# Gate and up of tiles 3 to 20 as a 2x2 block product of seven block products

## The chip, the cores and the metric

One NeuronCore of a Trainium2 chip runs the kernel. The metric is device time in microseconds (us) from one launch. Five engines work side by side, each in the order of its own program, and wait for each other by semaphores: TensorE (PE; its weight loads are listed as PEld), VectorE (DVE), ScalarE (ACT), GpSimd (POOL) and SyncE (SP), which issues the transfers of the weights.

## The reference, cut to what matters

Two layers of an encoder run over 576 tokens (512 of a prompt, 64 of a sample). Each layer holds two feed-forwards of this form, with d = 1024 and 2816 hidden channels:

```
def swiglu(x, w_gate, w_up, w_down):
    return (jax.nn.silu(x @ w_gate) * (x @ w_up)) @ w_down
...
    x = layer_norm(ALPHA * x + 0.5 * swiglu(x, lw['ffn1_gate'], lw['ffn1_up'], lw['ffn1_down']), g[0], b[0])
    mix, state = parallel_mixer(x, pos, a_past, rec[0], rec[1], rec[2], rec[3], rec[4], rec[5], lw)
    x = layer_norm(ALPHA * x + mix, g[1], b[1])
    x = layer_norm(ALPHA * x + cross_attention(x, mem_k, mem_v, lw['x_wq'], lw['x_wo']), g[2], b[2])
    x = layer_norm(ALPHA * x + 0.5 * swiglu(x, lw['ffn2_gate'], lw['ffn2_up'], lw['ffn2_down']), g[3], b[3])
```

## The kernel before

Tokens lie along the free axis, as two halves of 288; channels lie along the 128 partitions. Every operand of a large product is split into a high part (rounded to the type fp32r) and a low part (the rest), and a product is three matmuls: high by high, high by low, low by high (`passes`). Each matmul has 128 x 128 weights and 288 columns.

**Weights** come as a stream of 174 units per layer, each 128 x 8 x 128 floats (512 KB). SyncE writes unit n into place n % 3 of the ring `w_raw` (`RING = 3`); it issues unit n as soon as `unit_split` says that unit n - 3 has been split. GpSimd (`unit`) splits a unit into one of 12 slots: one whole-unit rounding (line 2135) and four subtractions of 256 columns (line 2142). It waits until the unit has landed and until TensorE is done with the slot's unit before (`unit_done`).

**A feed-forward** has 22 tiles of 128 hidden channels and 66 units. `head` does tiles 0 to 2 half by half of the tokens, while the norm before it is still being finished. Then the order, fixed in the stream and in the programs, is: gate and up of a tile (`proj` into the PSUM pairs A and B, 48 matmuls each), two units of `down` for the two hidden tiles before (96 matmuls into D0 and D1 by turns, eight output tiles), gate and up of the next tile, and so on. Such six units are called a half body here; a feed-forward has nine, most of them in a hardware loop. `tail` does tile 21 and the last two units of down by token halves, with the norm's sums of squares (`stats`) among them.

**Beside TensorE**, ScalarE takes silu of a gate tile from A (line 1099) and rounds the hidden tile to its high part (line 1103). VectorE multiplies by the up tile from B (line 1591), makes the hidden tile's low part (line 1595) and adds down's tiles into `y` (lines 1583 and 1609). At the end of a feed-forward ScalarE squares the tiles of `y`, GpSimd adds the squares (`squares_sum`, line 2175), and TensorE averages them over the partitions (`stats`, line 606). GpSimd's program splits the tail's units, then the first six units of the next stage, and then adds squares.

Of the kernel before, what the change touches and what calls it, by code (L numbers as in the profile page):

```python
# [74 lines left out]
SLOTS = 12  # L75
HEAD, TAIL, BODY = 6, 6, 12
BODIES = (FFN_UNITS - HEAD - TAIL - 6) // BODY
FFN_H = 6 + 2 + 4 * BODIES + 2


def slot_table():

    table = [(u + 6) % SLOTS for u in range(FFN_UNITS)]
    table += [i if i < HEAD else (i - HEAD) % 5 for i in range(MIX_UNITS + X_UNITS - 3)] + [HEAD - 1, 6, 7]
    table += [u % SLOTS for u in range(FFN_UNITS)]
    last = {s: u - UNITS for u, s in enumerate(table)}
    before = []
    for u, s in enumerate(table):
        before.append(last[s])
        last[s] = u  # L90
    return table, before


SLOT, BEFORE = slot_table()
for at_ in (0, FFN2_AT):
    for u_ in range(at_ + HEAD + 6, at_ + FFN_UNITS - TAIL):
        assert SLOT[u_] == SLOT[u_ - BODY] and BEFORE[u_] == u_ - BODY
# [16 lines left out]
    "act_step": 77, "stats_ready": 8, "stats_done": 16, "y_done": 64, "mean_sq": 8, "y_summed": 7, "gw_split": 1,  # L114
    "conv": 2, "rows": 1, "rowexp": 2, "c.sq": 2, "a.probs": 12, "a.pv": 10, "b.turned": 4, "b.sq": 2, "x.probs": 5,
    "x.pv": 3, "lam_ln": 1, "lam4": 1, "d.tanh": 2, "d.sqrt": 2, "d.out": 2, "rows_in": 1, "lf_ln": 1, "c.dT": 4,
    "c.abs": 4, "c.rstd": 2, "c.out": 2, "a.nmax": 12, "a.exp": 12, "b.rstd": 2, "b.out": 2, "xq1_hi": 1,
    "x.nmax": 5, "init": 0,
# [16 lines left out]
def build_program(nc, io, counts):  # L135
    made = {}
    with ExitStack() as ctx:
# [19 lines left out]
        w_raw = sb("w_raw", [P, RING, 8, P])  # L157
        w_0 = sb("w_0", [P, 5, 2, 8, P], F32R)
        T = [sb(f"scratch{i}", [P, XPW]) for i in range(6)]
# [5 lines left out]
        gw_raw = sb("gw_raw", [P, KT, 36])  # L165
        gw_hi = sb("gw_hi", [P, KT, 36], F32R)
        gw_lo = sb("gw_lo", [P, KT, 36], F32R)
        lru_w = sb("lru_w", [P, 4, P])
# [33 lines left out]
        with ExitStack() as s:  # L202

            w_6 = sb("w_6", [P, 2, 2, 8, P], F32R, scope=s)
            below_w_8 = sb("below_w_8", [P, 512], scope=s)
            w_8 = sb("w_8", [P, 4, 2, 8, P], F32R, scope=s)
            h_lo2 = sb("h_lo2", [P, 2, TOK], F32R, scope=s)
            below_w_5 = sb("below_w_5", [P, 656], scope=s)
            w_5 = sb("w_5", [P, 2, 8, P], F32R, scope=s)
            h_hi2 = sb("h_hi2", [P, 2, TOK], F32R, scope=s)  # L210
        with ExitStack() as s:
            beside_pa = sb("beside_pa", [P, 14 * TOK], scope=s)
            pt = sb("pt", [P, 2, 2, TP], scope=s)
# [24 lines left out]
        pad2 = sb("pad_s", [P, 7552])  # L238

        slots = [(w_0[:, i, 0], w_0[:, i, 1]) for i in range(5)] + [(w_5[:, 0], w_5[:, 1])]  # L240
        slots += [(w_6[:, i, 0], w_6[:, i, 1]) for i in range(2)] + [(w_8[:, i, 0], w_8[:, i, 1]) for i in range(4)]
# [68 lines left out]
        mean_sq = counted("mean_sq")  # L310
        mem_hi_done, mem_split = sem("mem_hi_done"), sem("mem_split")
# [19 lines left out]
        def inc(ins, c):  # L331
            c.n += 1
            ins.then_inc(c.sem, 1)


        @block.tensor
        def _(pe):
# [7 lines left out]
            with pe.Fori(0, DEPTH) as l:  # L345
# [126 lines left out]
                def tail(u, fi, j, h0, label):  # L472
# [3 lines left out]
                    pairs_read(A, B, D0, D1)  # L476
# [84 lines left out]

                def ffn(fi, u0, x_stage, h0, before, j):
# [1900 lines left out]
```

## Time and profile before

| what | value |
|---|---|
| runs | 2669.57, 2676.4 and 2677.67 us, median 2676.4 |
| span of the profiled execution | 2675.5 us |
| TensorE busy | 2556.2 us, 96% of the span, 18450 matmuls |
| GpSimd busy | 1542.6 us, 58% |
| VectorE busy | 1056.0 us, 39% |
| ScalarE busy | 583.9 us, 22% |
| transfers | 204 MB, 76 GB/s over the span |

The profiled execution's own time is its span, from its first to its last instruction. Busy times are averages over stages of different kinds: the four feed-forwards (each about 390 us with head and tail) and the mixers and cross attentions between them. Busy matmuls overlap in the trace, so their pace is read from a chain of many and not from the duration of one.

### The profile page before, as it was taken

The page shows a single profiled execution, that of the slowest core. Times are in us where ns is not written, and L with a number is a line of the kernel's source. Part 1 is how long each engine was busy: PE and PEld are TensorE (multiplying, and loading weights), DVE is VectorE, ACT ScalarE, POOL GpSimd, SP SyncE. Part 2 cuts the span into 40 slices and gives each one's busy share as a digit, 9 for nine tenths or more (in the row PEclk, how much of TensorE's full clock was granted, in tenths as well). Part 3 has the DMA queues.
Part 4 walks back from the last instruction along what each step waited for, and adds up shares of the span by engine and source line. Part 5 has one row for each costly group of instructions (what it writes and reads, how often), then busy time and mean ns, then how long its engine had stood idle before and what let it go on. Part 6 is the DMA issues. An engine that isn't in the chain of part 4 may idle for free.

```text
span 2675.5 us, 47942 instructions
## 1 busy us (share of the span) xinstructions
PE 2556.2 (96%) x18450; PEld 2444.5 (91%) x18450; DVE 1056.0 (39%) x1601; ACT 583.9 (22%) x1096; POOL 1542.6 (58%) x1877
## 2 busy tenths in 40 slices
PE   8999999999988899999999999999999879999997
PEld 7999999978767799999999999999787768999997
DVE  3222225654647622222422222256445575222224
ACT  2000004422315500000320000044223254000004
POOL 8866662733239686666486666626332588766641
PEclk9999999989979999999999999999889999999999
DMA  6322220212113132222132222202121121322201
GB/s 229 118 79 86 79 86 9 80 48 71 52 48 95 57 113 81 85 80 84 40 114 87 83 82 80 83 2 87 40 89 35 64 97 64 103 87 78 85 33 36
DMA packets 61099, 203.99 MB, mean 76 GB/s; under 512 B 6808, under 2 KB 13976, under 8 KB 60312
## 3 DMA queue, kind: packets, MB, share of 16 engines
q1 hardware_dynamic: 52288, 184.83, 21.3%
q10 hardware_dynamic: 8664, 17.17, 1.8%
q8 instruction: 96, 1.57, 0.2%
q14 instruction: 51, 0.42, 0.1%
HBM read 195.66 MB, written 7.88 MB: 76 GB/s over the span
## 4 chain that ended last, share of the span: by engine, by line
PE 84%; DVE 9%; POOL 3%; issue 3%; ACT 1%; DMA 0%; DVEq 0%; POOLq 0%; ACTq 0%
PE pairA L401 22%; PE pairD L401 20%; PE pairB L401 19%; PE pairD L410 8%; PE pairA L410 2%; PE pairB L410 2%; POOL scratch L2175 1%; PE pairD L671 1%; PE pairD L673 1%; POOL w L2142 1%; DVE prx L2098 1%; DVE scratch L1816 1%; DVE y L1634 1%; PE pairD L793 0%; PE pairB L828 0%
## 5 line engine op out<-in xcount | busy, mean ns | idle before, releaser
L2142 POOL TENSOR_TENSOR w<-w_raw,w 128x256 fp32r<-128x256 f32 x1372 | 1044.2, 792 | 28.6
L2135 POOL TENSOR_SCALAR w<-w_raw 128x1024 fp32r<-128x1024 f32 x343 | 365.3, 1065 | 808.3 <-issue 450.0
L401 PE MATMUL pairA<-x_hi,w 128*128 128x288 f32 x3136 | 570.3, 299 | 3.6 <-DVE scratch L1564 2.7
L401 PE MATMUL pairB<-x_hi,w 128*128 128x288 f32 x2752 | 497.1, 298 | 0.0
L401 PE MATMUL pairD<-h_hi,w 128*128 128x288 f32 x2688 | 481.0, 298 | 16.0 <-DVE kw L1906 6.3
L401 PEld LDWEIGHTS pairA<-x_hi,w 128*128 128x128 f32 x3136 | 473.9, 191 | 7.0 <-issue 6.1
L401 PEld LDWEIGHTS pairD<-h_hi,w 128*128 128x128 f32 x2688 | 403.8, 191 | 18.9 <-issue 8.4
L401 PEld LDWEIGHTS pairB<-x_hi,w 128*128 128x128 f32 x2752 | 413.9, 191 | 1.1 <-issue 0.2
L1609 DVE TENSOR_TENSOR y<-y,pairD 128x576 f32<-128x576 f32 x256 | 193.1, 754 | 561.6 <-PE pairD L401 561.6
L401 PE MATMUL pairA<-x_lo,w 128*128 128x288 f32 x1568 | 339.1, 298 | 0.0
L401 PE MATMUL pairB<-x_lo,w 128*128 128x288 f32 x1376 | 297.2, 298 | 0.0
L401 PE MATMUL pairD<-h_lo,w 128*128 128x288 f32 x1344 | 290.6, 298 | 0.0
L1103 ACT ACTIVATE h_hi<-scratch 128x576 fp32r<-128x576 f32 x72 | 49.4, 686 | 956.5 <-DVE scratch L1591 956.5
L401 PEld LDWEIGHTS pairA<-x_lo,w 128*128 128x128 f32 x1568 | 256.2, 191 | 0.0
L401 PEld LDWEIGHTS pairB<-x_lo,w 128*128 128x128 f32 x1376 | 223.7, 191 | 0.0
L401 PEld LDWEIGHTS pairD<-h_lo,w 128*128 128x128 f32 x1344 | 218.3, 190 | 0.0
L2175 POOL TENSOR_TENSOR scratch<-scratch 128x288 f32<-128x288 f32 x112 | 98.6, 880 | 192.9 <-ACT scratch L1120 188.9
L410 PE MATMUL pairD<-x_hi,w 128*128 128x288 f32 x832 | 175.7, 303 | 22.0 <-DVE w L1520 12.4
L1591 DVE SCALAR_TENSOR_TENSOR scratch<-scratch,pairB 128x576 f32<-128x576 f32 x72 | 54.0, 751 | 339.8 <-PE pairB L401 339.8
L410 PEld LDWEIGHTS pairD<-x_hi,w 128*128 128x128 f32 x832 | 138.0, 192 | 24.9 <-issue 19.6
L410 PE MATMUL pairD<-h_hi,w 128*128 128x288 f32 x768 | 158.4, 298 | 2.3 <-DVE h_lo L1770 2.3
L410 PEld LDWEIGHTS pairD<-h_hi,w 128*128 128x128 f32 x768 | 124.6, 188 | 4.7 <-DVE h_lo L1770 3.2
(340 smaller groups left out, 2925.0 us busy)
## 6 DMA issues: line engine op xcount, KB each, us to landing
w_raw<-in_stream SPq DMA_DIRECT2D x348, 512.0 KB, 3.4
out_ak<-pa ACTq DMA_DIRECT2D x2, 1152.0 KB, 4.7
out_y<-y SPq DMA_DIRECT2D x8, 288.0 KB, 2.2
mem_raw<-in_mem ACTq DMA_DIRECT2D x2, 1024.0 KB, 4.7
cst<-in_consts ACTq DMA_DIRECT2D x1, 1740.0 KB, 8.2
tb_dram<-in_rel ACTq DMA_DIRECT2D x2, 768.0 KB
y<-in_x ACTq DMA_DIRECT2D x2, 576.0 KB, 7.0
y<-in_x ACTq DMA_DIRECT2D x1, 1152.0 KB, 11.2
```

The lines of the kernel that those rows point to most:

```text
L401: ins.append(mm(out[0:m, half, 0:n], wt, mv_[:, c:c + n], start=(start and i == 0), stop=(stop and i == 2)))
L410: return [mm(out[:, 0:HT], wt, mv_[:, c], start=(start and i == 0), stop=(stop and i == 2)) for i, (wt, mv_) in enumerate(((wh, hi), (wh, ...
L671: i = mm(o[m, cols], lhs, dT[:, h, tok], start=True, stop=(t == 0))
L673: i = mm(o[m, cols], cs[r, p, st, 0:w], qw[r, p, tok], start=False, stop=True)
L1103: f(hs[t % 4][0], hf[:, 0:TOK], ACT.Copy).then_inc(h_hi_done.sem, 1)
L1591: v.scalar_tensor_tensor(out=both(hf[:, 0:TOK]), in0=both(sil[t % 2][:, 0:TOK]), scalar=0.5, in1=B.halves(), op0=ALU.mult, op1=ALU.mult).t ...
L1609: v.tensor_tensor(both(y[:, n]), both(y[:, n]), pair.halves(), ALU.add)\
L1634: v.scalar_tensor_tensor(out=y[:, n, half(h)], in0=y[:, n, half(h)], scalar=scalar, in1=t[:, 0:HT], op0=ALU.mult, op1=ALU.add).then_inc(us ...
L1816: step(v.reciprocal(r_, r_))
L2135: pool.tensor_scalar(hi, w_raw[:, j], 1.0, 0.0, ALU.mult, ALU.add).then_inc(unit_hi, 1)
L2142: i_ = pool.tensor_tensor(lo[:, b], w_raw[:, j, b], hi[:, b].bitcast(F32), ALU.subtract)
L2175: pool.tensor_tensor(s2[:, c], a[:, c], sil[n % 2][:, c], ALU.add)\
```

## The change

For tiles 3 to 20, gate and up are computed together. The 1024 input channels are cut in two halves, the tokens in two halves of 288, so that a tile pair is [gate; up] (a 2 x 2 matrix of blocks of weights: A11, A12 are the halves of gate, up has the halves called A21 and A22) by a 2 x 2 matrix of token blocks. Strassen's scheme in Winograd's form makes this of seven block products of 12 matmuls each, in place of eight.

- Four **weight sums** S1 to S4 per tile pair (128 x 512 each) are made by VectorE (`sums`); the high parts of three raw blocks and of the four sums are made by ScalarE (`raw_hi`, `sums_hi`), all seven low parts by GpSimd (`pair_lo`: 14 subtractions of 256 columns). The units of down are still split by GpSimd alone.
- Four **token sums** T1 to T4 (128 x 1152) are made once in each feed-forward's head, by VectorE with ScalarE's high parts (`tokens_made`, `tokens_hi`, `tokens_lo`).
- TensorE (`tile_pair`) runs the seven products into the four banks of A and B, three of them onto an earlier product in its bank. ScalarE keeps the first product (`keep_m1`), VectorE makes five **combinations** (`combine`) of the banks, ScalarE two halves of silu (`gate`).
- The parts for odd tiles lie in one set of places (x) and for even tiles in another (y); the tail's units lie where the token sums lay, and a slot table of its own (`unit_homes`) takes the place of the rotation over 12 slots.
- The gates' weights of the mixer are loaded later (`load_mixer`). The stream's order, its ring and SyncE's program are unchanged.

In a half body k of the diff, t is its first tile and r its second, with down between them.

```diff
+                def tile_pair(u, t, fi, off=0):
...
+                    unit_there(u + 1, BODY * off)
+                    pe.wait_ge(sum_lo.sem, at(sum_lo, 4, 4))
...
+                    tell_over(part(A.bank[0], A11, x_[0][0], True))
...
+                    part(A.bank[1], S2, tx[T2], True)
...
+                    part(B.bank[0], S1, tx[T1], True)
...
+                    part(B.bank[1], S3, tx[T3], True)
+                    pe.wait_ge(m1_kept.sem, at(m1_kept, 1, 1))
+                    part(A.bank[0], A12, x_[1][0], False)
+                    pe.wait_ge(combined.sem, at(combined, 5, 2))
+                    part(B.bank[0], S4, x_[1][1], False)
+                    pe.wait_ge(combined.sem, at(combined, 5, 3))
+                    part(B.bank[1], A22, tx[T4], False)
+                    units_over(2)
...
+                def raw_hi(fi, t, off=0):
...
+                    raw_there(act, l, u, off)
+                    raw_there(act, l, u + 1, off)
+                    room(act, l, u, off)
...
+                    for b, src in ((A11, g[:, 0:4]), (A12, g[:, 4:8]), (A22, up[:, 4:8])):
+                        f(blocks[b][0], src, ACT.Copy).then_inc(block_hi.sem, 1)
...
+                    def half_body(k, off=0):
+                        t, r = 2 * k + 3, 2 * k + 4
+                        if k:
+                            raw_hi(fi, r, off)
+                        keep_m1(fi, t, off)
+                        if k:
+                            sums_hi(fi, r, 0, off)
+                        gate(fi, t, 0, off)
+                        if k:
+                            sums_hi(fi, r, 2, off)
+                        gate(fi, t, 1, off)
+                        hidden_hi(fi, t, off)
+                        if k == 0:
+                            raw_hi(fi, r)
+                            sums_hi(fi, r, 0)
+                            sums_hi(fi, r, 2)
+                        more = k + 1 < HALVES
+                        if more:
+                            raw_hi(fi, t + 2, off)
+                        keep_m1(fi, r, off)
+                        if more:
+                            sums_hi(fi, t + 2, 0, off)
+                        gate(fi, r, 0, off)
+                        if more:
+                            sums_hi(fi, t + 2, 2, off)
+                        gate(fi, r, 1, off)
+                        hidden_hi(fi, r, off)
...
+                def sums(fi, t, first, off=0):
...
+                        v.tensor_tensor(raw[S1], up[:, 0:4], up[:, 4:8], ALU.add).then_inc(sum_made.sem, 1)
+                        v.tensor_tensor(raw[S3], g[:, 0:4], up[:, 0:4], ALU.add).then_inc(sum_made.sem, 1)
+                    else:
+                        dve.wait_ge(sum_made.sem, at(sum_made, 4, 1))
+                        v.tensor_tensor(raw[S2], raw[S1], g[:, 0:4], ALU.add).then_inc(sum_made.sem, 1)
+                        dve.wait_ge(sum_made.sem, at(sum_made, 4, 3))
+                        v.tensor_tensor(raw[S4], raw[S2], g[:, 4:8], ALU.add).then_inc(sum_made.sem, 1)
...
+                    if n == 0:
+                        dve.wait_ge(m1_kept.sem, at(m1_kept, 1, 1))
+                    dve.wait_ge(product.sem, at(product, 7, (2, 3, 4, 6, 7)[n]))
...
+                    def half_body(k, off=0):
+                        t, r = 2 * k + 3, 2 * k + 4
+                        more = k + 1 < HALVES
+                        if k:
+                            sums(fi, r, 0, off)
+                        combine(fi, t, h0, 0, off)
+                        if k:
+                            sums(fi, r, 2, off)
+                        combine(fi, t, h0, 1, off)
+                        combine(fi, t, h0, 2, off)
+                        combine(fi, t, h0, 3, off)
+                        combine(fi, t, h0, 4, off)
+                        hidden(fi, t, off)
+                        hidden_lo(fi, t, h0, off)
+                        if k == 0:
+                            sums(fi, r, 0)
+                            sums(fi, r, 2)
+                        for n in range(KT):
+                            down_add(k, n, off)
+                            if n == 5 and more:
+                                sums(fi, t + 2, 0, off)
+                        combine(fi, r, h0, 0, off)
+                        if more:
+                            sums(fi, t + 2, 2, off)
...
+                def pair_lo(u, fi, t, off=0):
...
+                    for n, (b, src) in enumerate(((A11, g[:, 0:4]), (A12, g[:, 4:8]), (A22, up[:, 4:8]))):
+                        pool.wait_ge(block_hi.sem, at(block_hi, 7, n + 1))
...
+                            if (n, k) == (2, 2):
+                                pool.wait_ge(sum_made.sem, at(sum_made, 4, 4))
...
+                    i_.then_inc(unit_split, 2)
+                    for n, b in enumerate(SUMS):
+                        pool.wait_ge(block_hi.sem, at(block_hi, 7, 4 + n))
...
+                    def half_body(k, off=0):
+                        u = at + HEAD + HALF * k
+                        pair_lo(u, fi, 2 * k + 3, off)
+                        unit(u + 2, off)
+                        unit(u + 3, off)
+                        pair_lo(u + 4, fi, 2 * k + 4, off)
```

**Where instructions stand now.** The rows below are those of the built programs, engine by engine; REGISTER_ALU and ISA rows set registers or wait, and what is waited for stands in brackets. Line numbers after the change are those of the changed kernel.

ScalarE, in the hardware loop before: one tile, with silu of bank pair A and the hidden tile's high part.

```order
L1098 REGISTER_ALU [waits pairA_full]
L1099 ACTIVATE scratch<-pairA 128x576 [waits pairB_free]
L1102 ISA
L1103 ACTIVATE h_hi<-scratch 128x576 [waits pairB_free]
L1093 ISA
```

ScalarE, at the start of the loop after: the first rows of a half body, from the raw blocks of r to the first half of t's silu.

```order
L416 ISA [waits unit_landed2,unit_landed1]
L1224 ACTIVATE w<-w_raw 128x512 [waits unit_done]
L1224 ACTIVATE w<-w_raw 128x512 x2
L1236 ISA
L1237 ACTIVATE scratch<-pairA 128x288 [waits product]
L1230 ISA
L1231 ACTIVATE w<-w_0f 128x512 [waits sum_made]
L1230 ISA
L1231 ACTIVATE w<-w_0f 128x512 [waits sum_made]
L1243 ISA
L1247 ACTIVATE scratch<-pairA 128x288 [waits product]
```

The first product of t (line 1237) is kept only behind three copies that wait for both raw units of r (`unit_landed`); before, nothing on ScalarE waited for a transfer here.

VectorE, in the loop before: the last two additions of a down, then the hidden tile and its low part.

```order
L1609 TENSOR_TENSOR y<-y,pairD 128x576 [waits pairD0_full]
L1609 TENSOR_TENSOR y<-y,pairD 128x576 [waits pairD1_full]
L1589 ISA
L1590 ISA [waits pairB_full]
L1591 SCALAR_TENSOR_TENSOR scratch<-scratch,pairB 128x576 [waits pairA_free]
L1594 ISA
L1595 TENSOR_TENSOR h_lo<-scratch,h_hi 128x576 [waits h_hi_done]
```

VectorE, in the loop after: from the sixth addition of a down to the last weight sum of the tile pair t + 2.

```order
L1862 TENSOR_TENSOR y<-y,pairD 128x576 [waits pairD1_full]
L412 ISA
L416 ISA [waits unit_landed1,unit_landed0]
L1801 TENSOR_TENSOR e_0f<-w_raw 128x512 [waits unit_done]
L1802 TENSOR_TENSOR scratch<-w_raw 128x512
L1861 ISA
L1862 TENSOR_TENSOR y<-y,pairD 128x576 [waits pairD0_full]
L1862 TENSOR_TENSOR y<-y,pairD 128x576 [waits pairD1_full]
L1817 ISA
L1818 ISA [waits m1_kept]
L1825 TENSOR_TENSOR scratch<-pairA,scratch 128x288 [waits product]
L1804 ISA
```

Hidden and its low part (lines 1832 and 1838) have moved ahead of all eight additions; the sums S1 and S3 (lines 1801 and 1802) stand among the additions, and S2 and S4 (lines 1805 and 1807, the next rows) behind the first combination of r, which waits for a product.

GpSimd, in the loop before: one unit.

```order
L2132 ISA [waits unit_landed0]
L2135 TENSOR_SCALAR w<-w_raw 128x1024 [waits unit_done]
L2137 REGISTER_ALU
L2142 TENSOR_TENSOR w<-w_raw,w 128x256 [waits unit_hi]
L2142 TENSOR_TENSOR w<-w_raw,w 128x256 x3
```

GpSimd, in the loop after: the end of the low parts of a tile pair t (its last two sums), and the first unit of down.

```order
L2458 TENSOR_TENSOR e<-e_0f,e 128x256 [waits block_hi]
L2458 TENSOR_TENSOR e<-e_0f,e 128x256
L2454 REGISTER_ALU
L2458 TENSOR_TENSOR w<-w_0f,w 128x256 [waits block_hi]
L2458 TENSOR_TENSOR w<-w_0f,w 128x256
L412 ISA
L2421 ISA [waits unit_landed2]
L2427 TENSOR_SCALAR w<-w_raw 128x1024 [waits unit_done]
L2429 ISA
L2434 TENSOR_TENSOR w<-w_raw,w 128x256 [waits unit_hi]
L2434 TENSOR_TENSOR w<-w_raw,w 128x256 x3
```

A unit of down, which had only its own transfer and slot to wait for, now stands behind subtractions that wait for ScalarE's rounding of the sums.

## Rows read from the trace of the kernel before

**Rows 1.** The page: span, and TensorE's busy time, share and instructions.

```profile
span 2675.5 us, 47942 instructions
PE 2556.2 (96%) x18450; PEld 2444.5 (91%) x18450; DVE 1056.0 (39%) x1601; ACT 583.9 (22%) x1096; POOL 1542.6 (58%) x1877
```

**Rows 2.** Windows over two feed-forwards' loops; busy time and instructions by engine, PEclk granted clock.

```profile
53.00:400.00 347.00, 345.44 (x2592) 345.21 (x2592) 88.58 (x109) 23.84 (x36) 237.16 (x296) 1.00 0.28 93
...
2272.00:2618.00 346.00, 345.48 (x2592) 345.27 (x2592) 87.54 (x108) 23.85 (x36) 207.44 (x258) 1.00 0.24 76
```

**Rows 3.** The chain in order of time: start, length, engine, tile, line, matmuls.

```profile
130.74 6.40 PE pairA L401 x48
...
143.54 12.80 PE pairD L401 x96
...
558.32 8.76 PE pairB L401 x48
```

**Rows 4.** Timeline of GpSimd: start, length, operation, tiles, count.

```profile
61.50 1.05 POOL L2135 TENSOR_SCALAR w<-w_raw 128x1024 fp32r<-128x1024 f32 x1
62.64 2.81 POOL L2142 TENSOR_TENSOR w<-w_raw,w 128x256 fp32r<-128x256 f32 x4
65.42 1.06 POOL L2135 TENSOR_SCALAR w<-w_raw 128x1024 fp32r<-128x1024 f32 x1
...
157.81 3.34 POOL L2142 TENSOR_TENSOR w<-w_raw,w 128x256 fp32r<-128x256 f32 x4
```

**Rows 5.** Timeline of VectorE: start, length, operation, [idle before, by whom ended].

```profile
37.17 0.46 DVE L1572 TENSOR_TENSOR h_lo<-scratch,h_hi 128x288 fp32r<-128x288 f32 x1 [0.51 <-ACT h_hi L1079]
...
130.92 0.75 DVE L1591 SCALAR_TENSOR_TENSOR scratch<-scratch,pairB 128x576 f32<-128x576 f32 x1 [9.42 <-PE pairB L401]
...
909.65 0.76 DVE L1673 TENSOR_TENSOR x_lo<-y,x_hi 128x576 fp32r<-128x576 f32 x1
...
924.94 0.46 DVE L1564 SCALAR_TENSOR_TENSOR scratch<-scratch,pairD 128x288 f32<-128x288 f32 x1 [0.88 <-ACT scratch L1075]
925.91 0.77 DVE L1572 TENSOR_TENSOR h_lo<-scratch,h_hi 128x288 fp32r<-128x288 f32 x1 [0.51 <-ACT h_hi L1079]
...
929.46 0.46 DVE L1572 TENSOR_TENSOR h_lo<-scratch,h_hi 128x288 fp32r<-128x288 f32 x1 [0.51 <-ACT h_hi L1079]
```

**Rows 6.** Groups of instructions: the hidden tile's low part, mean ns of one.

```profile
L1595 DVE TENSOR_TENSOR h_lo<-scratch,h_hi 128x576 fp32r<-128x576 f32 x72 | 85.4, 1186 | 54.2 <-ACT h_hi L1103 54.2
```

**Rows 7.** Timeline of ScalarE.

```profile
131.71 0.69 ACT L1103 ACTIVATE h_hi<-scratch 128x576 fp32r<-128x576 f32 x1 [6.59 <-DVE scratch L1591]
...
928.98 0.45 ACT L1079 ACTIVATE h_hi<-scratch 128x288 fp32r<-128x288 f32 x1 [1.03 <-DVE scratch L1564]
934.24 0.41 ACT L1075 ACTIVATE scratch<-pairD 128x288 f32<-128x288 f32 x1 [4.81 <-PE pairD L410]
```

**Rows 8.** Waits: who waited for whom, us in total, times, longest.

```profile
POOL w L2135 <- PE pairA L401: 128.3, 54, 2.5
```

**Rows 9.** DMA issues: KB each, median us from issue to landing.

```profile
w_raw<-in_stream SPq DMA_DIRECT2D x348, 512.0 KB, 3.4
```

**Rows 10.** Timeline of TensorE: the first tile after the head, twice.

```profile
53.79 0.52 PE L401 MATMUL pairA<-x_hi,w 128*128 128x288 f32 x2 [0.91 <-POOL w L2142]
...
948.27 0.50 PE L401 MATMUL pairA<-x_hi,w 128*128 128x288 f32 x2 [0.89 <-DVE scratch L1564]
```

**Rows 11.** Timeline of GpSimd and TensorE at the end of the first feed-forward.

```profile
402.65 2.82 POOL L2142 TENSOR_TENSOR w<-w_raw,w 128x256 fp32r<-128x256 f32 x4
413.81 0.81 POOL L2175 TENSOR_TENSOR scratch<-scratch 128x288 f32<-128x288 f32 x1 [8.35 <-ACT scratch L1120]
...
422.87 0.65 PE L606 MATMUL pairA<-scratch,cst 128*128 128x288 f32 x2
```

**Rows 12.** Windows in the first mixer, columns as in rows 2.

```profile
550.00:560.00 10.00, 8.04 (x28) 4.59 (x28) 5.03 (x16) 4.51 (x10) 1.29 (x2) 0.65 0.16 52
553.00:563.00 10.00, 10.00 (x33) 6.76 (x34) 5.22 (x12) 4.96 (x12) 3.85 (x5) 0.50 0.02 9
```

More of the change, by code:

```diff
@@ L73 @@
 assert UNITS % 6 == 0 and FFN_UNITS % 6 == 0 and (MIX_UNITS + X_UNITS) % 6 == 0
[L75 to L91, printed above, removed]
@@ L94, with unit_homes @@
-SLOT, BEFORE = slot_table()
+HEAD, TAIL, HALF = 6, 6, 6
+HALVES = (FFN_UNITS - HEAD - TAIL) // HALF
+BODY = 2 * HALF
+BODIES = (HALVES - 1) // 2
+PAIRS = 2 * HALVES
+FFN_H = 6 + PAIRS + 2
+A11, S2, S1, S3, A12, S4, A22 = range(7)
+SUMS = (S1, S3, S2, S4)
+T2, T1, T3, T4 = range(4)
+SETS = (("e0", "e1", "e2", "sc", "b0", "b1", "b2"), ("b3", "b4", "b5", "b6", "b7", "b8", "b9"))
+D_SLOTS, TAIL_SLOTS = (5, 8), (9, 8, 10, 11, 12, 13)
+TAIL_OVER = {62: 2, 63: 3, 64: 4, 65: 7}
+def unit_homes():
+    parts = {i: (f"b{2 * i}", f"b{2 * i + 1}") for i in range(5)}
+    parts |= {5: ("d0",), 6: ("t0",), 7: ("t1",), 8: ("d1",), 9: ("e0", "e1")}
+    parts |= {10: ("t0",), 11: ("t1",), 12: ("t2",), 13: ("t3",), "x": SETS[0], "y": SETS[1]}
+    ffn = list(range(HEAD)) + HALVES * ["x", "x", *D_SLOTS, "y", "y"] + list(TAIL_SLOTS)
+    mixer = [i if i < HEAD else (i - HEAD) % 5 for i in range(MIX_UNITS + X_UNITS - 3)] + [HEAD - 1, 6, 7]
+    table = ffn + mixer + ffn
+    held = dict.fromkeys([q for p in parts.values() for q in p], -UNITS)
+    for turn in range(2):
+        over = []
+        for u, home in enumerate(table):
+            second = home in ("x", "y") and over and u % 2
+            over.append(over[-1] if second else max(held[q] for q in parts[home]))
+            for q in parts[home]:
+                held[q] = u
+        held = {q: u - UNITS for q, u in held.items()}
+    return table, over
@@ L1105, in ffn @@
-                    for t in (3, 4):
-                        tile(t, 0)
-                    with act.Fori(0, BODIES) as i:
-                        for t in range(5, 9):
-                            tile(t, 4 * i)
-                    h_hi_done.n += 2 + 4 * BODIES
+                    def half_body(k, off=0):
[25 more added lines that the diff above has]
+                        hidden_hi(fi, r, off)
@@ new lines, in combine @@
+                def combine(fi, t, h0, n, off=0):
+                    at = pair_counts(l, fi * PAIRS + t - 3, off)
+                    kept, v_ = sil[1][:, half(0)], sil[1][:, half(1)]
+                    up0, up1, g1 = hf[:, half(0)], hf[:, half(1)], sil[0][:, half(1)]
+                    m6, m5, m7 = (b.t[:, 0:HT] for b in (A.bank[1], B.bank[0], B.bank[1]))
+                    if n == 0:
+                        dve.wait_ge(m1_kept.sem, at(m1_kept, 1, 1))
+                    dve.wait_ge(product.sem, at(product, 7, (2, 3, 4, 6, 7)[n]))
+                    if n in (1, 2):
+                        dve.wait_ge(combined.sem, at(combined, 5, n))
+                    if n == 1 and t > 3:
+                        dve.wait_ge(h_ready.sem, l * h_ready.per + (h0 + t + 3) + 4 * off)
+                    out, a, b, op = ((v_, m6, kept, ALU.subtract), (up1, v_, m5, ALU.subtract), (up1, up1, m7, ALU.add),
+                                     (g1, m5, v_, ALU.subtract), (up0, v_, m7, ALU.add))[n]
+                    v.tensor_tensor(out, a, b, op).then_inc(combined.sem, 1)
@@ L2214, in _ @@
             s2_added.n, stats_ready.n = 8 * (KT - 2), 8
+            for c, per in ((product, 7), (m1_kept, 1), (combined, 5), (gate_on, 2), (h_made, 1), (block_hi, 7),
+                           (sum_made, 4), (sum_lo, 4)):
+                c.n = 2 * PAIRS * per
             y_added.n, E("y_summed").n = 2 * (KT - 2), 7
```

338 lines of the change are left out of this document (252 added, 86 removed), and 4 rows, old and new, of the table COUNTS.

## The prediction

> **What bounds the kernel now.** I read the shares of busy time first: TensorE 96% [rows 1]. Since that is an average over stages, the windows over the gate, up and down loops come next: in 347 us TensorE is busy 345, its clock is granted in full, GpSimd works 207 to 237 us and VectorE 88 [rows 2]; the other two feed-forwards read alike. The chain of waits in order of time says the same: 48 matmuls in 6.40 us for a gate or an up, 96 in 12.80 for a down, end to end [rows 3], so 0.1333 us each. Six units are a half body (tile pair X, down, tile pair Y): 288 matmuls, 38.4 us, nine times in each of four feed-forwards. GpSimd there waits for TensorE to give a slot free [rows 8]: it is ahead.
>
> **What the change removes.** A tile pair goes from 96 to 84 matmuls. 18 pairs x 4 x 12 x 0.1333 = **115 us**, and a half body to 35.2 us, if nothing waits. Nobody waits for throughput: per half body GpSimd gets 28 subtractions (2.81 / 4 = 0.70, with the hand-over 0.705) and two whole units of 3.92 [rows 4], 27.6 us; twelve VectorE operations with two SBUF operands beside it cost it some 0.5 each (3.34 against 2.81 for four [rows 4]), 6 more. That is just under 35.2. What counts is the order in which engines stand, which is new.
>
> **Prices.** VectorE, two SBUF operands: 0.46 (288 wide) and 0.76 (576) with GpSimd at rest, 0.77 and 1.19 beside it [rows 5, 6]; by a straight line 0.69 and 1.10 for the 512 of a weight sum, 1.36 alone for the 1152 of a token sum. One operand in PSUM, 288 wide: 0.46 [rows 5]. ScalarE: copies 0.45 and 0.69, so 0.64 for 512; a bank of 288 0.41 [rows 7]. A product (12 matmuls) 1.60. From the end of a TensorE group to its reader 0.18 (130.74 to 130.92 [rows 3, 5]); other hand-overs I put at 0.1. A unit's transfer lands 3.4 us after issue [rows 9], and its issue after the release I put at 0.2. D is the start of down, R that of pair Y, P that of the next pair X.
>
> **Wait one, at each pair X.** Its sums S2 and S4 stand on VectorE behind the first combine of the pair Y before it. That one needs Y's second product: R + 3.20 + 0.18, and ends at R + 3.84. S2 and S4 (GpSimd stands still, so 0.69 each) end at R + 5.3. Only then may GpSimd make its sixth subtraction, and S1 and S3 follow: five of 0.705, R + 8.85. The high parts of S2 and S4 stand on ScalarE behind Y's gate, which needs product five: R + 8.0 + 0.18 + 0.41, then 0.64 each, R + 9.25 and 9.9. Four subtractions from R + 9.25 end at R + 12.1, and P is R + 12.2 where TensorE was done at R + 11.2. Cost **1.0 us** (0.8 to 1.5).
>
> **Wait two, inside pair X.** The raw ring still has three places. The up unit of the next Y takes the place of the first down unit, which GpSimd splits only after all of pair X's low parts: P - 0.1 + 3.92, with 0.5 for VectorE's hidden tile beside it P + 4.3; the transfer lands at P + 7.9. Two engines stand in front of that landing with work that X itself needs. ScalarE's three copies of Y's blocks come before it keeps X's first product: 7.9 + 3 x 0.64 + 0.41 = P + 10.2, and product five, due at P + 6.4, starts at P + 10.3 (3.9 lost). VectorE's sums of Y come before X's combines: from P + 10.2 a combine (0.46), S2 and S4 (1.10 each, since GpSimd works on Y then), a combine (0.46), with hand-overs P + 13.5; product six needs that second combine and is due at P + 11.9 (1.6 lost). Cost **5.5 us**; with sums at 0.69 and an undisturbed unit 4.2, and 6.5 if the landing is a microsecond later. I take 5.5 since GpSimd is at work beside them.
>
> **Wait three, in down.** VectorE's additions stood before the hidden tile; now hidden and its low part come first. Third tile of down needs the first one's bank: D + 0.18 + 0.46 (last combine) + about 1.0 (hidden, between 0.76 and 1.19) + 0.69 (ScalarE [rows 7]) + 1.0 (low part) + 0.75 (addition, as any with a bank of 576 [rows 5]) + 0.4 of hand-overs = D + 4.5, due at D + 3.2. Cost **1.3 us** (0.8 to 2.0).
>
> So a half body takes 35.2 + 1.0 + 5.5 + 1.3 = 43.0 us where it took 38.4. Each of the three comes eight times in a feed-forward, since the first half body is written out otherwise: there the sums of Y stand between hidden and the additions, 4.2 + 4 x 1.10 + 0.5 = D + 9.1, **5.9 us** (4.2 if the sums run at 0.69).
>
> **Ends of a feed-forward.** *Before the first pair*: VectorE gets eight token operations of 1.36 (10.9), some 0.6 of waits, then a half tile (1.45) and four sums (3.0 to 4.6), and GpSimd nine subtractions (6.6) behind the last sum. From the third half tile, which ends at 929.9 [rows 5], that is 952.5 to 954.1, where TensorE now starts pair A at 948.27 [rows 10]; in the kernel's first feed-forward, from 37.6 [rows 5], it is 60.2 to 61.8 against 53.79 [rows 10]. I take 7 us for that one and 5 for each of the other three: **22**. *At the end*: the second unit of the tail needs a slot that the last down holds until R, and behind it GpSimd now has five tail units and the six of the next stage: 11 x 3.92 = R + 43, then seven additions of squares at 0.81 [rows 11], R + 49.5. TensorE asks for them 168 matmuls after the last pair (R + 12.1 + 22.4 = 34.5). Now GpSimd is done with units at 405.5 and adds from 413.8, and the matmul over the squares is at 422.87 [rows 11]: nothing waits. Cost **15 us** (12 to 18) in three of four, since behind the last no stage follows: 45.
>
> **Clock.** Loops stand at 1.00, the full level [rows 2]; in the mixer, where TensorE had been busy 8.0 of 10 us with 28 matmuls, 0.50, the half level, was granted [rows 12], and a group of 48 that began in it took 8.76 us instead of 6.40 [rows 3]: 2.4. I put that down for the eleven long waits (heads, first downs, three tails), **26** (0 to 103, if each wait two counts too).
>
> **Sum.** 32 x 7.8 = 250, + 4 x 5.9 = 24, + 22 + 45 + 26 - 115 = +252. The sum is made on the profiled execution's span, 2675.5 [rows 1], which lies within 1 us of the median 2676.4 of the runs shown; so **2927 us**. With all low ends: 32 x 5.8 + 17 + 19 + 36 - 115 = +143, 2818. With all high ends: 32 x 10 + 30 + 26 + 54 + 103 - 115 = +418, 3094.
>
> **Rivals.** *Clock falls in each turn (12%)*: wait two leaves TensorE with nothing for 3.9 us in every half body. For it: rows 12 show the half level after gaps; against it: product five at the half level ends before VectorE lets product six go, so it is partly hidden. 32 x 2.4 on top: 3004. The Trainium skill ("TensorE: Matmul & The Clock Gate", section on HAM oscillation in real kernels) describes this: a loop that waits for a transfer in each turn starts each turn at the slow level. No run of the kernel before shows it, since its loops have no such gap.
>
> *Landing not late (5%)*: wait two is nothing, because the second raw unit of Y is there before P. It would need the unit before it split by P - 3.6, so pair X's low parts done by about R + 4.5, before S4 exists. 252 - 32 x 5.5 = +76: 2752.
>
> *The gain arrives (5%)*: GpSimd and the sums are ahead by a whole pair, as GpSimd is ahead now [rows 8], and TensorE stays the bound in all loops and at their ends: 2676 - 115 = 2561. The place that decides is the combine of Y that S2 and S4 of X stand behind: from 3.6 us of waits in a half body on (115 / 32) the gain is gone, and from nothing on if the ends cost the 117 that I gave them. Against it: the program's order, in which these engines have no choice.
>
> **Numbers.** The forecast has 78%. The range 2820 to 3050 holds it and the clock rival, nearly to their bounds, and leaves out the other two. Within 0.3% (8 us; no more than that can this kernel's measurement tell from no change) only an accident of the terms ends: 2%. Faster 6%, slower 92%.
>
> **What would show it.** In the loops after: a gap of TensorE of about 4 us before the fifth product, released by ScalarE (the kept product); one of 1 to 2 us before the sixth, by VectorE; one before down's third tile, by VectorE; one of about 1 us before each X, by GpSimd. GpSimd idle for many us before one subtraction of X's third block, for VectorE's sum. ScalarE idle before the copies of raw blocks, for the transfer. Half bodies 43 us apart. TensorE's wait at the first stats behind three feed-forwards, about 15 us, for GpSimd. Wrong would be: down units split before P, transfers much under 3.4 us, or gaps that the clock doubles.

## The result and the profile after

The changed kernel takes 2937.9 us (median of 4 runs, 2936.1 to 2939.4), the kernel before 2677.0 beside it: a ratio of 1.099, 95% interval 1.096 to 1.102. The forecast was 2927 us, slower.

The page of the changed kernel, the lines that answer to [rows 1]:

```profile
span 2937.6 us, 49986 instructions
PE 2542.5 (87%) x17586; PEld 2408.3 (82%) x17586; DVE 1452.7 (49%) x2281; ACT 909.4 (31%) x1760; POOL 1767.4 (60%) x2165
```

TensorE has 864 matmuls fewer and is busy only 14 us less: many of them ran slower. The windows, columns as in [rows 2], first over the same stretch, then over seven turns (half bodies) of the first loop, from the start of one pair Y at 95.61 to another's at 401.03:

```profile
53.00:400.00 347.00, 293.20 (x2022) 287.54 (x2022) 153.02 (x236) 88.68 (x174) 245.12 (x306) 0.92 0.21 74
95.61:401.03 305.42, 265.22 (x1851) 259.83 (x1849) 135.34 (x210) 78.23 (x154) 213.73 (x266) 0.94 0.21 72
```

A turn is 305.42 / 7 = 43.6 us, and in each TensorE is idle (305.42 - 265.22) / 7 = 5.7. The rest over the 35.06 us that a turn takes with nothing in its way (measured below) is 2.8 us, most of it matmuls at the half level of the clock: PEclk is 0.94 where it was 1.00. Who waited for whom in the whole program (us in total, times, longest):

```profile
POOL w L2451 <- DVE w_0f L1807: 362.4, 32, 12.3
ACT w L1224 <- DMA w_raw<-in_stream: 233.1, 32, 7.4
DVE w_0f L1801 <- DMA w_raw<-in_stream: 209.0, 32, 6.6
PE pairA L666 <- ACT scratch L1237: 119.7, 32, 3.8
PE pairA L734 <- POOL scratch L2502: 57.6, 11, 18.1
PE pairA L666 <- POOL w L2458: 52.6, 36, 8.7
PE pairD L487 <- DVE y L1862: 31.4, 32, 1.7
PE pairD L487 <- DVE y L1856: 19.5, 4, 4.9
```

GpSimd, which waited for TensorE before [rows 8], now stands still 11.3 us in each of 32 turns for the sums S2 and S4, and ScalarE and VectorE stand 7 us for a transfer. TensorE's four kinds of wait are the forecast's: product five for the kept product (32 times 3.7), X for GpSimd (32 times 0.9, the other four are the heads), down's third tile for VectorE, the stats behind three feed-forwards.

One turn by engine. Its pair X begins at 151.16. GpSimd's timeline:

```profile
144.22 0.74 POOL L2451 TENSOR_TENSOR w<-w_raw,w 128x256 fp32r<-128x256 f32 x1 [11.62 <-DVE w_0f L1807]
...
150.85 1.57 POOL L2427 TENSOR_SCALAR w<-w_raw 128x1024 fp32r<-128x1024 f32 x1
152.51 3.23 POOL L2434 TENSOR_TENSOR w<-w_raw,w 128x256 fp32r<-128x256 f32 x4
```

It stands 11.62 us, makes X's low parts, and only then splits the first down unit, until 155.74 (152.51 + 3.23). The raw unit that takes its ring place is there some 3.8 us later, when ScalarE and VectorE, which waited for it, go on. ScalarE:

```profile
159.56 1.67 ACT L1224 ACTIVATE w<-w_raw 128x512 fp32r<-128x512 f32 x3 [7.33 <-DMA w_raw<-in_stream]
161.14 0.39 ACT L1237 ACTIVATE scratch<-pairA 128x288 f32<-128x288 f32 x1
```

VectorE:

```profile
159.60 0.69 DVE L1801 TENSOR_TENSOR w_0f<-w_raw 128x512 f32<-128x512 f32 x1 [6.58 <-DMA w_raw<-in_stream]
...
161.70 0.46 DVE L1825 TENSOR_TENSOR scratch<-pairA,scratch 128x288 f32<-128x288 f32 x1 [0.80 <-ACT scratch L1237]
...
163.81 0.93 DVE L1825 TENSOR_TENSOR scratch<-scratch,pairB 128x288 f32<-128x288 f32 x2
```

TensorE, the first matmuls of product one, five, six and of down's third tile:

```profile
151.16 0.37 PE L666 MATMUL pairA<-x_hi,e 128*128 128x288 f32 x1 [0.93 <-POOL w L2458]
...
161.58 0.61 PE L666 MATMUL pairA<-x_hi,w 128*128 128x288 f32 x1 [3.80 <-ACT scratch L1237]
...
164.63 0.44 PE L666 MATMUL pairB<-x_hi,w 128*128 128x288 f32 x1
...
173.26 0.53 PE L487 MATMUL pairD<-h_hi,w 128*128 128x288 f32 x2 [1.09 <-DVE y L1862]
```

Both engines copy and add the late blocks of Y before they touch what X needs, and TensorE loses 3.80 us. Product six follows product five without a gap, since product five took 161.58 to 164.63 = 3.05 us in place of 1.6. The windows of this piece show why:

```profile
151.20:157.80 6.60, 6.59 (x48) 6.35 (x48) 1.07 (x2) 0.69 (x1) 6.43 (x8) 1.00 0.10 29
157.80:161.50 3.70, 0.00 (x0) 0.00 (x0) 1.29 (x2) 1.94 (x5) 3.04 (x5) 0.81 0.37 131
161.50:164.90 3.40, 3.32 (x14) 3.32 (x15) 2.98 (x5) 1.10 (x4) 3.40 (x4) 0.50 0.28 111
164.90:168.30 3.40, 3.40 (x20) 3.40 (x20) 0.46 (x1) 1.78 (x4) 3.40 (x6) 0.70 0.27 88
```

The clock falls to its half level (1.2 GHz) in the gap, stays there through product five and comes back in product six.

### The profile page after: what moved, and what is told of

Read it like the earlier page. It is cut to its first block and busy times, and to the rows that moved or that the text cites. A ratio compares the mean times of both kernels' runs of the same rounds, so it can differ in the third digit from the quotient of the medians.

```text
span 2937.6 us, 49986 instructions
## 1 busy us (share of the span) xinstructions
PE 2542.5 (87%) x17586; PEld 2408.3 (82%) x17586; DVE 1452.7 (49%) x2281; ACT 909.4 (31%) x1760; POOL 1767.4 (60%) x2165
## 5 line engine op out<-in xcount | busy, mean ns | idle before, releaser
L2451 POOL TENSOR_TENSOR w<-w_raw,w 128x256 fp32r<-128x256 f32 x360 | 311.5, 893 | 412.0 <-DVE w_0f L1807 362.4
L2434 POOL TENSOR_TENSOR w<-w_raw,w 128x256 fp32r<-128x256 f32 x556 | 441.9, 825 | 11.6
L2427 POOL TENSOR_SCALAR w<-w_raw 128x1024 fp32r<-128x1024 f32 x139 | 165.1, 1188 | 349.1 <-issue 344.7
L487 PE MATMUL pairD<-h_hi,w 128*128 128x288 f32 x1536 | 293.9, 305 | 67.1 <-DVE y L1862 31.4
L487 PEld LDWEIGHTS pairD<-h_hi,w 128*128 128x128 f32 x1536 | 237.5, 195 | 78.4 <-DVE y L1862 39.0
L2458 POOL TENSOR_TENSOR w<-w_0f,w 128x256 fp32r<-128x256 f32 x360 | 274.6, 796 | 0.0
L666 PEld LDWEIGHTS pairA<-x_hi,w 128*128 128x128 f32 x864 | 169.6, 220 | 127.2 <-ACT scratch L1237 127.2
L666 PE MATMUL pairB<-tq,w 128*128 128x288 f32 x1728 | 249.8, 297 | 0.0
L666 PEld LDWEIGHTS pairB<-tq,w 128*128 128x128 f32 x1728 | 239.3, 190 | 0.0
L487 PE MATMUL pairD<-h_hi,d 128*128 128x288 f32 x1152 | 205.2, 294 | 0.0
L1224 ACT ACTIVATE w<-w_raw 128x512 fp32r<-128x512 f32 x180 | 100.9, 617 | 233.1 <-DMA w_raw<-in_stream 233.1
L666 PE MATMUL pairB<-x_hi,w 128*128 128x288 f32 x576 | 152.8, 341 | 2.9 <-DVE scratch L1825 2.7
```

What stands on the lines that cost most here:

```text
L487: ins.append(mm(out[0:m, half, 0:n], wt, mv_[:, c:c + n], start=(start and i == 0), stop=(stop and i == 2)))
L666: ins.append(mm(bank.t[:, 0:HT], wt[:, k], mv_[:, k], start=(start and k == i_ == 0), stop=(k == 3 and i_ == 2), skip_group_check=not start))
L1224: f(blocks[b][0], src, ACT.Copy).then_inc(block_hi.sem, 1)
L2427: pool.tensor_scalar(hi, w_raw[:, j], 1.0, 0.0, ALU.mult, ALU.add).then_inc(unit_hi, 1)
L2434: i_ = pool.tensor_tensor(lo[:, b], w_raw[:, j, b], hi[:, b].bitcast(F32), ALU.subtract)
L2451: i_ = pool.tensor_tensor(lo[:, c], src[:, c], hi[:, c].bitcast(F32), ALU.subtract)
```

## The experiments

The theory: three orders of instructions on VectorE and ScalarE cost the turns, and one order on GpSimd the tails; the work itself has room. The rivals: GpSimd's rate sets the turn, so that a wait taken away opens elsewhere; or the clock, and not the waits, is what is paid.

**First product kept ahead of the late copies.** 2804.6 us, ratio 1.049 (1.044 to 1.054).

```diff
-                        if k:
-                            raw_hi(fi, r, off)
                         keep_m1(fi, t, off)
+                        if k:
+                            raw_hi(fi, r, off)
```

On VectorE, `sums(fi, r, ..)` moved likewise behind X's third combine.

> Inside pair X ScalarE keeps the first product before it copies the raw blocks of Y, and VectorE makes three of the four combines of X before the sums of Y. Theory (two engines stand in front of a late landing with work that X itself needs): the gap of 3.8 us before product five goes in 32 turns, and the half clock behind it (product five 3.25 us in place of 1.6, products six and seven 4.1 to 4.7 in place of 3.2) goes with it: 32 x 6.4 = 205 us less than the changed kernel's 2938, so 2733; if the sums of Y now hold up the last combine, hidden and the additions of down by 2 us, 2797. Rival (GpSimd's rate sets the turn, and the gap would only open elsewhere): a turn stays within 1 us of 44.05, 2906 or more. Rival (landing not late): no change, 2938.

The upper of the theory's two numbers (2797) came, within 8 us. The gap before product five is gone, and the one in down grew from 1.0 to 2.0. VectorE and TensorE there:

```profile
118.08 1.12 DVE L1807 TENSOR_TENSOR w_0f<-w_0f,w_raw 128x512 f32<-128x512 f32 x1
119.12 0.44 DVE L1825 TENSOR_TENSOR scratch<-pairB,scratch 128x288 f32<-128x288 f32 x1
...
123.74 0.53 PE L487 MATMUL pairD<-h_hi,w 128*128 128x288 f32 x2 [1.99 <-DVE y L1862]
```

X's fourth combine now stands behind the sums, and hidden tile and additions behind it. Wait two is the order; GpSimd's rate doesn't set the turn.

**Additions first in down.** 2887.6 us, ratio 1.081 (1.077 to 1.086).

```diff
-                        hidden_lo(fi, t, h0, off)
...
                             down_add(k, n, off)
+                            if n == 0:
+                                hidden_lo(fi, t, h0, off)
+                            if k == 0 and n in (1, 3):
+                                sums(fi, r, 0 if n == 1 else 2)
```

> In down VectorE adds the first tile's bank between the hidden tile and its low part, and in the first half body the sums of Y stand between later additions. Theory (wait three is VectorE's order): the gap of 0.92 to 1.1 us before down's third tile goes in 32 turns (32 us) and most of the 4.9 us in the four first half bodies (16 of 19.5): 2938 - 48 = 2890; 2906 if only the loops' gap goes. Rival (the turn is set by the landing of Y's second unit and what follows it, and every microsecond saved in down is waited for there): no change, 2938 within 8.

50 us less, as the theory has it: wait three is VectorE's order, in the turns and in the first half bodies.

**Sums of X early.** 2730.6 us, ratio 1.023 (1.019 to 1.027).

```diff
                                 sums(fi, t + 2, 0, off)
+                                sums(fi, t + 2, 2, off)
                         combine(fi, r, h0, 0, off)
-                        if more:
-                            sums(fi, t + 2, 2, off)
```

On ScalarE all of `sums_hi(fi, t + 2, ..)` moved ahead of `keep_m1(fi, r)`.

> All four sums of the next X are made in down on VectorE (before Y's combines) and their high parts on ScalarE before Y's first product is kept. Theory (GpSimd makes X's low parts late since it waits 11.3 us for S2 and S4, and only then splits the down unit whose ring place Y's second unit takes): the gap of 0.95 us before X goes, the down unit is split some 4 us earlier in the turn, so the landing comes 4 us earlier and the gap of 3.8 us before product five goes too, with the half clock behind it: 32 x (0.95 + 6.4) = 235 us, 2703; 2770 if a gap of 2 us is left before product five or opens at Y for ScalarE's copies. Rival (GpSimd is at its rate and 11.3 us of idle time only move to another place in the turn): 2906 or more.

This one move takes 207 us, between the theory's numbers. Wait one is gone and the landing is hardly late any more: ScalarE waits 23.1 us for it in 32 turns, where it waited 233.1. TensorE's waits in a turn are now these:

```profile
153.64 0.40 PE L666 MATMUL pairB<-x_hi,w 128*128 128x288 f32 x1 [0.80 <-DVE scratch L1824]
161.24 0.54 PE L487 MATMUL pairD<-h_hi,w 128*128 128x288 f32 x2 [0.97 <-DVE y L1861]
```

So the head of the chain is S2 and S4 standing behind a combine: GpSimd late, down's unit split late, ring place freed late, transfer late, both engines blocked by it. VectorE's two sums and ScalarE's copies of them moved together here; what each of the two moves gives alone was not run.

**TensorE kept busy in the gap.** 2900.2 us, ratio 1.086 (1.081 to 1.091).

```diff
+                    if free:
+                        pe.wait_ge(D0.free.sem, D0.free.value(l, free[0]) + free[1])
+                        for _ in range(24):
+                            mm(D0.t[:, 0, 0:HT], blocks[A11][0][:, 0], x_hi[:, 0, 0:HT], start=True, stop=True)
                     pe.wait_ge(m1_kept.sem, at(m1_kept, 1, 1))
```

> 24 more matmuls of 288 columns, whose result is not used, stand on TensorE in the wait before product five of every X in the loops, so that it isn't idle there; nothing else moves. Theory (the wait itself is an order of engines, and the clock behind it is partly hidden by VectorE's second combine, which product six would wait for): product five takes 1.6 us in place of 3.25, product six then waits some 1.6 us, products six and seven take 3.2 in place of 4.1 to 4.7: 32 x 1.2 = 38 us less, 2900. Rival (the clock alone makes what the sum of waits lacks, 94 us): 2844. Rival (the clock falls again in the wait before product six, or not because of this gap): no change, 2938.

38 us less, the theory's number. The windows of the same piece of a turn, and TensorE's waits in it:

```profile
155.80:159.50 3.70, 3.25 (x26) 3.01 (x24) 1.29 (x2) 2.04 (x5) 3.13 (x5) 1.00 0.44 112
159.50:162.90 3.40, 2.51 (x17) 2.27 (x18) 2.99 (x5) 2.41 (x5) 3.40 (x4) 1.00 0.32 128
```

```profile
159.48 0.40 PE L666 MATMUL pairA<-x_hi,w 128*128 128x288 f32 x1 [0.45 <-ACT scratch L1241]
162.22 0.40 PE L666 MATMUL pairB<-x_hi,w 128*128 128x288 f32 x1 [0.89 <-DVE scratch L1829]
```

The clock stays full and product six now waits 0.89 us for VectorE. From the start of product five to the start of down it is 6.03 us (159.48 to 165.51) where it was 7.26 (161.58 to 168.84), so 1.2 less; without that wait it would be 2.1 less. Some 40% of what the clock gives back is taken by the wait that the slow matmuls had covered. The clock is worth 38 / 32 = 1.2 us of a turn; the rival (94 us) falls.

**Squares between the units.** 2906.6 us, ratio 1.087 (1.084 to 1.091).

```diff
-                units(mix, mix + HEAD)
+                units(mix, mix + 2)
                 squares_sum(0, 0)
+                units(mix + 2, mix + HEAD)
                 squares_sum(0, 1)
```

> GpSimd adds up the squares of a norm's first half after two of the next stage's six units and those of the second half after the other four, where it did all six units first. Theory (the wait of 18.06 us at the first stats behind three feed-forwards is the order of units and additions on GpSimd): three waits of 18 us and the half clock in and behind them go: 2938 - 54 to - 65, about 2878. Rival (GpSimd is behind by its whole queue, and the mixer or the next feed-forward then waits for the units that come later): 2925 or more.

31 us, half of what was expected. Two waits of TensorE are left behind the feed-forward:

```profile
480.42 0.75 PE L734 MATMUL pairA<-scratch,cst 128*128 128x288 f32 x2 [2.43 <-POOL scratch L2502]
503.72 0.58 PE L496 MATMUL pairD<-x_hi,w 128*128 128x288 f32 x1 [4.37 <-DVE y L1925]
```

18.06 and 1.82 became 2.43 and 4.37, so 13 us, three times: the second half's squares now stand behind four units and its norm is late. That is 39 us of waits where the median fell by 31; the spans of the two profiled executions differ by 36 (2937.6 and 2901.5). The order is the cause, and this first cut of it was not the best.

**The loops' orders together, without and with the squares.** X's combines one and two, S1 and S3 of Y, combine three, S2 and S4 of Y; down's first addition ahead of hidden_lo; the next X's sums two and two behind down's third and fifth tile; ScalarE as above. 2687.5 us (1.005, 1.002 to 1.008), and with the squares 2643.7 us (0.989, 0.986 to 0.991).

> The orders of the loops together: the first product is kept before Y's blocks are copied, Y's sums stand behind X's second and third combine, the addition of down's first tile stands between hidden and its low part, and the next X's four sums stand behind down's third and fifth tile. Theory (all three waits of a turn are orders of VectorE and ScalarE, and GpSimd has just time enough): turns of 35.2 to 35.8 us where the run with the early sums had 37.3, and 16 us less in the first half bodies: 2731 - 32 x 1.8 - 16 = 2657. Rival (GpSimd's rate: 14 + 14 subtractions, two units and VectorE's conflicts beside them come to more than 35.2 us): turns of 36.5 to 37 with GpSimd hardly idle, 2690 or more.

> The orders of the loops together and GpSimd's squares between the units. Theory (the waits of loops and tails are apart): the run without the squares' order less 54 to 65 us: 2597. Rival (the units of the next stage that now come later hold up its loops): no more than 20 us less than that run.

Both times are above their theories (2657 and 2597), the first by 30 us and next to its rival's number. Turns are 36.0 us, between theory and rival, and one wait of 0.6 us in down is left; the run with one sum behind each of down's tiles, below, decides against the rival. The squares are worth 44 us here, less than the 54 to 65 expected and more than the rival's 20. With them the block product takes 1.1% less than the kernel before.

**Sums ahead of the token low parts.** In the head, `sums(fi, 3, ..)` ahead of `tokens_lo(fi)`, `raw_hi` and `sums_hi` with it. 2645.7 us, ratio 0.990 (0.988 to 0.992): nothing gained, the theory of the head missed.

> All orders of loops and tails, and at the head of a feed-forward the copies and sums of the first pair's blocks stand before the low parts of the token sums on VectorE. Theory (the head's wait of 8.7 us in the first and 6.0 us in the other feed-forwards is GpSimd waiting for sums that stand behind 10.9 us of token operations): GpSimd begins the first pair's subtractions some 6 us earlier, and 8.7 + 3 x 6.0 = 27 us go, some of it with the clock: 2597 - 27 = 2570, which is 2676 less the 115 us of removed matmuls and 9 left over. Rival (the token low parts, not the weight sums, come last there): the wait stays or grows, 2597 or more. Of before against this: theory 0.96, rival that GpSimd's rate eats the gain 1.00.

Timelines of VectorE and GpSimd in this run's first head, and of the first pair:

```profile
47.95 7.32 DVE L1788 TENSOR_TENSOR tq<-tq_f,tq 128x1152 fp32r<-128x1152 f32 x4
...
50.41 3.65 POOL L2458 TENSOR_TENSOR e<-e_0f,e 128x256 fp32r<-128x256 f32 x2
...
59.74 0.61 PE L666 MATMUL pairA<-x_hi,e 128*128 128x288 f32 x1 [6.63 <-POOL w L2458]
```

The changed kernel's own, where the sums come behind the token low parts:

```profile
43.16 5.16 DVE L1789 TENSOR_TENSOR tq<-tq_f,tq 128x1152 fp32r<-128x1152 f32 x4
...
55.72 1.41 POOL L2458 TENSOR_TENSOR e<-e_0f,e 128x256 fp32r<-128x256 f32 x2
...
61.76 0.61 PE L666 MATMUL pairA<-x_hi,e 128*128 128x288 f32 x1 [8.71 <-POOL w L2458]
```

GpSimd began 6.5 us earlier and ended only 2 us earlier: run side by side, four token low parts take 7.32 in place of 5.16, and two subtractions 3.65 in place of 1.41. The four heads tell the rest: TensorE's waits there were 8.7, 6.0, 1.8 and 6.0 us and are 6.6, 4.5, 4.4 and 4.5, so the third head lost half of what the others gained. VectorE stands there in front of the sums, whose places TensorE still holds, with the token low parts behind it:

```profile
1354.68 0.69 DVE L1800 TENSOR_TENSOR e_0f<-w_raw 128x512 f32<-128x512 f32 x1 [4.04 <-PE pairD L496]
```

**One sum behind each of down's tiles.** 2606.1 us, ratio 0.976 (0.972 to 0.979).

```diff
+                            if more and k and 2 <= n < 6:
+                                one_sum(fi, t + 2, n - 2, off)
```

> As the run with all orders of loops and tails, but the four sums of the next X stand one each behind down's third to sixth tile in place of two and two, and in the first half body the first sums and copies of Y stand ahead of X's last combine. Theory (the 0.6 us that a turn still waits in down, and the 2.7 and 1.7 us of the first half bodies, are VectorE's place of two sums in a row, not GpSimd's rate): turns of 35.4 us in place of 36.0, 32 x 0.6 = 19, and 4 x 4 = 16 in the first half bodies: 2644 - 35 = 2609. Rival (GpSimd's rate, busy 30.5 of 36 us in a turn, is what is left): no change, 2644 within 8.

As the theory has it. The same 140.30 us (four turns of this run) in the windows, of the run with two and two, then of this one:

```profile
193.40:333.70 140.30, 137.84 (x1031) 136.79 (x1030) 81.62 (x118) 45.89 (x85) 115.85 (x149) 1.00 0.25 86
```

```profile
193.40:333.70 140.30, 140.30 (x1059) 140.30 (x1058) 84.66 (x121) 47.92 (x89) 122.75 (x153) 1.00 0.26 90
```

TensorE is busy in all 140.30 us, with the clock full, and a turn is 35.06 us (pairs Y start at 194.30 and 229.36). GpSimd works 122.75 / 4 = 30.7 us of it, so its rate is not the bound.

**Head still earlier, squares behind one and three units.** 2611.5 us, ratio 0.978 (0.975 to 0.981): the heads lost what the tails gained.

> The same loops; the first pair's sums stand ahead of the token sums, behind the second half tile, and GpSimd adds the squares behind one and three of the next stage's six units. Theory (at the head GpSimd's start is what counts, and the squares only have to stand early enough for the two waits of 2.4 and 4.4 us that are left behind each of three feed-forwards): 4 x 4.5 = 18 us at the heads and 3 x 5 = 15 at the tails less than the run with the spread loops: 2609 - 33 = 2576. Rival (VectorE and GpSimd slow each other at the head so much that the order doesn't matter, as the last order of the head gained nothing): 2600 or more.

VectorE's first sum and TensorE's first pair in the first head:

```profile
40.77 0.69 DVE L1802 TENSOR_TENSOR e_0f<-w_raw 128x512 f32<-128x512 f32 x1 [5.18 <-PE pairD L496]
...
64.90 0.60 PE L666 MATMUL pairA<-x_hi,e 128*128 128x288 f32 x1 [11.50 <-DVE scratch L1761]
```

The sums' places are still TensorE's until 40.6; VectorE stands 5.18 us in front of them with all token operations behind it, and TensorE waits 11.50 us for VectorE. At all four heads that is 45.7 us, where it was 22.5 in the run before.

**The best of each.** The spread loops, with the sums ahead of the token low parts in the head and the squares behind one and three units. 2586.8 us, ratio 0.968 (0.965 to 0.971).

> The spread loops with the tail of the last run (squares behind one and three units) and the head of the run before it (first pair's sums between the token sums and their low parts). Theory (these three places add up): the head's waits are 6.6 and 4.5 us in place of 8.7 and 6.0, so 2.1 + 3 x 1.5 = 6.6 us; the tails' 2.4 + 6.3 us become 0.4 + 2.2, three times, so 18 us: 2606 - 25 = 2581, ratio to before 0.966. Rival (what a tail saves is waited for later in the mixer, as GpSimd's last units come later): 2600 or more.

The three add up within the interval (theory 2581), but the heads gave less than was put: TensorE's waits there fell by 2.5 us and not by 6.6, since the third has 4.4 where it had 1.8. TensorE's largest wait in it, before the first pairs, where the kernel before stands 0.9 us each [rows 10]:

```profile
PE pairA L666 <- POOL w L2476: 20.0, 4, 6.7
```

It is 85 us faster than before (2671.4 - 2586.8) where 115 us of matmuls are gone; the four heads take 20.0 - 4 x 0.9 = 16 of the difference.

## Why the prediction was right, and where it was off

| step | predicted | measured |
|---|---|---|
| turn (half body) in the loops | 43.0 | 43.6 |
| wait one, before X | 1.0 | 0.93 |
| wait two, before product five | 3.9 | 3.8 |
| wait two, before product six | 1.6 | 0 |
| half level of the clock in a turn, and restarts behind its gaps | 0 | 2.8 |
| wait three, down's third tile | 1.3 | 1.0 |
| down of the first half body, four | 24 | 19.5 |
| first pairs, four | 22 | 19 |
| tails, three | 45 | 54 |
| clock behind the eleven long waits | 26 | 22 |

(First pairs: the waits of 8.7, 6.0, 1.8 and 6.0 us, less the 0.9 that the kernel before stands at each. Clock: the matmuls in these stages that start more than 0.18 us after the one before them, without a wait, at what they take over 0.1333; 26 us, less 5 in the kernel before.)

The mechanism was right: the first and third experiment each took wait two away, by its last and by its first link, the second took wait three, the squares' order moved the tails. The claim that nobody waits for throughput was right too, and on the safe side: 33.6 us of GpSimd in a half body were worked out, 30.7 are there.

What was off is the clock, "I put that down for the eleven long waits", with the product-six half of wait two. The clock granted in the trace fell in each of the 32 turns, so the premise of the rival "clock falls in each turn" held. Its price did not: from product five on the half level costs 2.1 us of a turn and covers the wait of 0.89 us for VectorE that is there at the full level, so the net is 1.2 us a turn, which the run with the filled gap measured on its own, where the rival took 2.4 on top of a wait of 1.6. The Trainium skill ("TensorE: Matmul & The Clock Gate", section on HAM oscillation in real kernels) describes a loop that waits for a transfer in each turn and starts each turn at the slow level; the trace agrees (0.50 behind the gap in the windows above). The other 0.7 us of the 2.8 is time lost around each gap, which the prediction left out: the first experiment's turn of 38.5 us, at the full clock, has gaps of 2.0 and 0.9 and is still 0.5 longer than 35.06 and these.

Over 32 turns, 8.6 us each are lost in place of 7.8, which adds 25 us, and the tails add 9. The first downs, the first pairs and the clock behind the long waits take 11 off, and the matmuls that are gone are worth 119 us and not 115: 36 turns of 38.36 us (the kernel before starts a down at 66.67 and the eighth behind it at 373.52) become turns of 35.06. By these terms the time would be 270 us longer; the spans differ by 262, and that it lies so near the forecast of 252 is in part luck. The stretch of the first mixer and cross attention took 13 us less in this execution than in that of the kernel before, with as many matmuls and as much idle time of TensorE (39.3 us) but a higher granted clock. First after, then before, columns as in [rows 2]:

```profile
542.08:995.50 453.42, 414.14 (x2862) 364.76 (x2860) 266.80 (x438) 172.69 (x342) 217.77 (x256) 0.95 0.19 61
```

```profile
461.83:928.04 466.21, 426.90 (x2862) 372.33 (x2860) 266.56 (x437) 173.04 (x342) 234.02 (x275) 0.92 0.19 62
```

In the profiles of the other runs the two stretches of this kind took 451 to 470 us, so no effect of the change is to be read from it. Some 5 us stay open. The tails were off by 3 us each since the eleven units of GpSimd took 45.4 us (446.42 to 491.81) where 43 were put: the matmul over the squares, put at R + 49.5, stands at 498.75, R + 52.8 (R = 445.93, the last pair's start in the first feed-forward).

The prediction said that what counts is the order in which the engines stand. The runs show how far that goes: the order was the whole loss in the loops, and with it mended they do what the rival "the gain arrives" says.

## What to carry to other kernels

When new work is threaded into engines that run in program order, list for each instruction what its wait stands in front of; a copy of a later tile's data must stand behind everything that the current tile needs, and one input that an engine waits 11 us for may be the first link of waits that show elsewhere, here of two of a turn's three. Price a drop of the clock together with the next wait behind it: the slower matmuls can hide a wait that is due anyway. Here the bound engine's gain was seen only when the others' orders were mended as well: +9.9% against -3.2% for the same matmuls.

## What was not expected of the hardware

A gap of 2 us in down with one of 0.95 before X, in the first experiment, brought the half level in every second turn of the first loop: pairs Y start at 94.89, 134.90 and 173.41, so turns are 40.0 and 38.5 us long by turns. Why only every second turn, no run tells. Windows behind that gap in two turns in a row:

```profile
123.70:133.70 10.00, 9.96 (x63) 9.96 (x64) 4.69 (x7) 1.67 (x3) 8.21 (x12) 0.83 0.27 102
163.70:173.70 10.00, 9.96 (x75) 9.96 (x76) 6.21 (x8) 1.68 (x3) 8.27 (x12) 1.00 0.28 104
```

VectorE and GpSimd can both be slower side by side, 1.4 times and 2.6 times in the head above, so that an earlier start gained less than a third. The Trainium skill ("SBUF — State Buffer", section "Who interferes with whom") says that a VectorE instruction with two SBUF inputs contends with a GpSimd instruction that reads SBUF; the trace agrees in kind (both slower). How the loss is shared between them was not tried.
